# Interleaving the emission of neighbouring SSD chunks, with the SiLU of z and the state update moved into the chunk's loop

## The chip, the cores and the metric

The kernel runs on all eight cores of one Trainium2 chip. Each core takes one of the eight prompt sequences (2048 rows) and 16 of the 128 sample sequences (8 rows each, 128 rows in all). The cores exchange nothing. The time is that of the slowest core, in microseconds (us).

## The reference

One layer of a hybrid decoder, x of width 1024. With h = RMSNorm(x), one projection `w_in` (1024 x 12320) gives the inputs of three branches and their gates:

```
y_pool = pool_mixer(u) * silu(z_pool)
xs, B, C = split(silu(causal_dwconv(xbc)))         # 32 heads x 64, 4 groups x 128 states
y_ssm = ssd_scan(xs, dt, A, B, C, h0) + D * xs     # chunks of 128 rows
y_ssd = rmsnorm(y_ssm * silu(z_ssd))
y_att = mem_attention(q, k, v) * silu(z_att)
x_out = x + (sum of sigmoid(gate_b) * (y_b @ W_b)) @ w_out
```

The scan works in chunks of 128 rows. With acs the cumulated sum of dt * A in a chunk, each chunk computes for every head (L is exp of the differences of acs under the diagonal):

```
y_diag = (C B^T * L) @ (x dt)
y_off  = (C @ h_prev) * exp(acs)
h      = h_prev * exp(acs_end) + B^T @ (x dt exp(acs_end - acs))
```

Outputs are y for both parts, the new pooling, convolution and SSD states, and the memory keys and values of the prompt.

## The kernel before, in words

The program goes through five tiles in turn: four prompt tiles of 512 rows (four chunks of 128 each) and one sample tile of 128 rows (one chunk). Each tile runs the same stages: norm and transpose into `hT`, pooling branch, attention branch, SSD branch, output projection. Ahead of the first tile stands the projection of the memory's keys and values. Weights come in slabs of 1024 x 512 (float32 in HBM, bf16 on chip) through a ring of four buffers; GpSimd's queue issues their DMAs, SyncE's queue those of x.

The order on each engine is the order in which the Python code emits operations: `P.op` appends to one list per engine, and every engine works its list in that order. Dependencies are tracked by buffer name and turned into semaphore waits. A wait stops all that stands behind it in the same list. A buffer placed over the memory of older ones inherits waits on all their readers and writers (`claim`). Reads of a PSUM bank count as writes of it, so two engines read one bank one after the other.

In the SSD stage, `chunk(j)` is a generator that emits one chunk in three parts:
- the head: cumulated sums through TensorE, small copies and Exps, `xdt` = x dt and `xdd` = x dt decay (two VectorE multiplies of 128x2048), `CBm` = C B^T under the mask, and for z four groups of eight matmuls (`tmm`) with the SiLU into `szs`;
- the loop over eight half-groups `hb` of four heads, two for each of four groups. `stage1(hb)` is twelve matmuls into a bank of the ring `trr` (banks 3 and 4), four Exps into `E` on ScalarE, and one VectorE operation that makes `MT`. `stage2(hb)` is four matmuls of `MT` and `xdt`. `stage1(hb + 1)` is emitted ahead of `stage2(hb)`. After every second half-group, one matmul with `hst_b` gives y_off, and five VectorE operations put `yv` together; the first is called t1 below, the last multiplies with the SiLU of z;
- the tail: for four groups a matmul, two VectorE operations that update the state `hst`, and its copy `hst_b` on ScalarE; then the sum of squares of `yv` (`rstd_of`: Square on ScalarE, a small VectorE step, Ln and Exp), the scaled `yn`, two times eight transposes and two VectorE operations that write `ysT`.

The driver at the end of the stage runs the first part of chunk 0, then for each chunk its loop, the head of the next, and its tail. Lines 372 and 375 in the profile are the helpers of all matmuls and transposes, 385 and 401 those of ScalarE, 388, 392, 397 and 403 those of VectorE, 136 the DMAs. `gate_proj` follows the scan, with the scratch rings `gt` and `tmpm`. The option `pool_eng` is not set: all that it names runs on VectorE.

## Time and profile before

| | us |
|---|---|
| median of 2 runs | 3405.34 (3393.31 to 3417.36) |
| the profiled execution | 3396.52 |
| its span, on the slowest core (core 1) | 3395.0 |
| spans of all cores | 3358.8 to 3395.0 |
| TensorE busy, matmuls | 2026.4 (60%) |
| VectorE busy | 1374.9 (40%) |
| ScalarE busy | 1091.3 (32%) |
| GpSimd busy | 237.7 (7%) |

The span runs from the first to the last instruction of the slowest core; the execution's own time has 1.5 us around it. Busy times are averages over stages that differ. The mean granted clock of TensorE is between 0.711 and 0.716 of full speed on all cores.

### The profile page before, as it was taken

What the parts mean: (1) busy time and instruction counts of PE and PEld (TensorE: products, weight loads), DVE (VectorE), ACT (ScalarE), POOL (GpSimd) and SP (SyncE); (2) the same over time, 40 slices, a digit from 0 to 9 for tenths busy, and PEclk for the clock granted to TensorE, in tenths of its full rate; (3) what the DMA queues carried; (4) which work ended last, traced back from release to release, by engine and by line L of the source; (5) the groups of instructions that cost most, each with busy time, mean ns of one, the idle gap of its engine ahead of it and who ended that gap; (6) DMA issues with size and microseconds to landing.
All of it is one profiled execution on the core that took longest, in us unless ns stands there. A gap on an engine that the chain in (4) does not pass through costs nothing.

```text
span 3395.0 us, 34327 instructions; the slowest of 8 cores (3358.8 to 3395.0 us)
## 1 busy us (share of the span) xinstructions
PE 2026.4 (60%) x10647; PEld 1011.2 (30%) x10647; DVE 1374.9 (40%) x2553; ACT 1091.3 (32%) x2066; POOL 237.7 (7%) x279
## 2 busy tenths in 40 slices
PE   2486566566764666586647565866556744445454
PEld 1233223223331332233223232332223333333332
DVE  1423455624144564242446543334466330024553
ACT  1223444312334433123444422224434212223332
POOL 1000000000000000000000000100000012111010
PEclk8787765597887666787875577977665876566556
DMA  5874420447753004674620336834103487695657
GB/s 86 132 99 48 53 25 1 81 72 127 100 75 48 3 10 79 122 106 63 88 38 1 50 69 129 120 46 68 26 1 50 106 141 114 105 150 99 192 162 131
DMA packets 220931, 272.78 MB, mean 80 GB/s; under 512 B 11984, under 2 KB 191184, under 8 KB 220688
## 3 DMA queue, kind: packets, MB, share of 16 engines
q0 software_dynamic: 203552, 228.93, 43.4%
q1 hardware_dynamic: 17200, 41.65, 4.2%
q8 instruction: 89, 1.46, 0.2%
q14 instruction: 90, 0.74, 0.1%
HBM read 440.60 MB, written 30.51 MB: 139 GB/s over the span
## 4 chain that ended last, share of the span: by engine, by line
PE 32%; DVE 25%; ACT 16%; DMA 14%; issue 11%; DVEq 1%; ACTq 0%; POOL 0%; SPq 0%; POOLq 0%
PE psb L372 28%; DVE cacc L397 7%; DVE t L388 5%; PE psb L375 3%; ACT cacc L385 3%; ACT E L385 2%; DMA slab<-w_so 2%; DMA xt<-xp 2%; ACT junk L385 2%; ACT cext L401 2%; DMA h0n<-sts 1%; DVE hf L397 1%; DVE hst L388 1%; ACT L385 1%; DMA Kb<-ck 1%
## 5 line engine op out<-in xcount | busy, mean ns | idle before, releaser
L372 PE MATMUL psb<-hT,slab 128*128 128x512 bf16 (+1 forms) x2880 | 659.8, 388 | 64.2 <-DMA slab<-w_in 51.7
L372 PEld LDWEIGHTS psb<-hT,slab 128*128 128x128 bf16 x2880 | 289.9, 110 | 376.5 <-issue 162.7
L397 DVE SCALAR_TENSOR_TENSOR cacc<-cext,cwT,cacc 128x512 f32<-128x512 f32 (+1 forms) x360 | 242.3, 673 | 129.2 <-ACT cacc L385 102.7
L385 ACT ACTIVATE E<-psb,ssd_small 128x128 f32<-128x128 f32 x544 | 199.4, 367 | 265.0 <-PE psb L372 179.7
L372 PE MATMUL psb<-slab,hT 128*128 128x512 bf16 (+1 forms) x1080 | 258.1, 400 | 10.2 <-DMA slab<-w_in 3.9
L136 POOL DMA_DIRECT2D slab<-w_in x125 | 109.7, 881 | 1983.6 <-PE psb L372 1904.8
L372 PE MATMUL psb<-abf,ident_b 32*128 32x128 bf16 x1088 | 207.9, 291 | 7.5 <-DVE ysT L388 7.5
L385 ACT ACT_TABLE_LOAD x85 | 109.1, 1283 | 253.7 <-PE psb L372 161.1
L385 ACT ACTIVATE gt<-psb 128x512 f32<-128x512 f32 (+1 forms) x120 | 64.0, 533 | 378.1 <-PE psb L372 377.9
L388 DVE TENSOR_TENSOR tmpm<-psb,gt 128x512 f32<-128x512 f32 (+1 forms) x80 | 49.0, 612 | 295.8 <-PE psb L372 276.8
L372 PE MATMUL psb<-ysT,slab 128*128 128x512 bf16 (+1 forms) x640 | 137.1, 371 | 49.5 <-DMA slab<-w_so 48.2
L397 DVE SCALAR_TENSOR_TENSOR MT<-E,CBm 128x512 bf16<-128x512 f32 x136 | 93.9, 690 | 167.1 <-ACT E L385 167.1
L372 PEld LDWEIGHTS psb<-slab,hT 128*128 128x128 bf16 x1080 | 106.8, 108 | 146.3 <-issue 64.7
L372 PE MATMUL psb<-maskb_p,ident_b 128*128 128x128 bf16 x512 | 144.6, 283 | 0.0
L375 PE MATMUL psb<-ident_f,xn 128*128 128x128 f32 x152 | 36.9, 424 | 166.3 <-DVE xn L392 166.3
L375 PE MATMUL psb<-ident_b,yn 128*128 128x128 bf16 x272 | 31.7, 308 | 174.9 <-DVE yn L392 174.9
L375 PE MATMUL psb<-ident_b,xc 128*128 128x128 bf16 x272 | 33.6, 250 | 171.7 <-ACT xs_tm L401 140.8
L372 PE MATMUL psb<-xdt,MT 128*128 128x64 bf16 x544 | 53.0, 238 | 115.1 <-DVE MT L397 115.1
L745 DVE TENSOR_REDUCE ast<-psb 128x2 f32<-128x512 f32 x34 | 23.5, 692 | 221.0 <-PE psb L372 137.6
L385 ACT ACTIVATE xc<-cacc 128x512 bf16<-128x512 f32 (+1 forms) x80 | 45.2, 565 | 182.8 <-DVE cext L403 169.6
L397 DVE SCALAR_TENSOR_TENSOR hf<-h0n,cdN,psb 128x128 f32<-128x128 f32 x256 | 88.8, 347 | 28.7 <-DVE hf L397 8.3
L403 DVE COPY chist<-cext 128x3 f32<-128x3 f32 x96 | 17.8, 186 | 198.5 <-ACT cext L401 198.5
(206 smaller groups left out, 3017.0 us busy)
## 6 DMA issues: line engine op xcount, KB each, us to landing
slab<-w_in POOLq DMA_DIRECT2D x120, 1024.0 KB, 14.1
slab<-w_so POOLq DMA_DIRECT2D x20, 1024.0 KB, 16.6
ssm_s<-hf POOLq DMA_DIRECT2D x16, 1024.0 KB, 9.3
slab<-w_po POOLq DMA_DIRECT2D x10, 1024.0 KB, 10.5
slab<-w_ao POOLq DMA_DIRECT2D x10, 1024.0 KB, 17.8
slab<-w_o POOLq DMA_DIRECT2D x10, 1024.0 KB, 12.9
xt<-xp SPq DMA_DIRECT2D x16, 512.0 KB, 3.9
xr<-xp SPq DMA_DIRECT2D x16, 512.0 KB, 7.5
```

Source lines behind the costliest of these rows:

```text
L136: o = Op(eng, lambda e: e.dma_start(out=out, in_=in_), is_dma=True)
L372: P.op("pe", lambda e: e.matmul(out, lhsT=lhsT, rhs=rhs, start=start, stop=stop), reads, writes)
L375: P.op("pe", lambda e: e.transpose(out, in_, ident), reads, writes)
L385: P.op("act", lambda e: e.activation(out=out, in_=in_, func=func, **kw), reads, writes)
L388: P.op(eng, lambda e: e.tensor_tensor(out=out, in0=in0, in1=in1, op=op), reads, writes)
L397: P.op(eng, lambda e: e.scalar_tensor_tensor(out=out, in0=in0, scalar=scalar, in1=in1, op0=op0, op1=op1), reads, writes)
L401: P.op("act", lambda e: e.activation(out=out, in_=in_, func=AF.Copy), reads, writes)
L403: P.op(eng, lambda e: e.tensor_copy(out=out, in_=in_), reads, writes)
L745: P.op("dve", (lambda o_, i_: (lambda e: e.tensor_reduce(out=o_, in_=i_, axis=AX.X, op=ALU.max)))(a_.a(hb * 2, [1, 2]), pf[bs[hb]].a(0, [2 ...
```

## The change

In prompt tiles, the chunk generator now yields after each piece of the head (four pieces, "H" and "HB"), after each half-group ("B", and "BT" for the last) and after each piece of the tail ("T", three). The driver emits, for each half-group of chunk j, one piece of the tail of chunk j-1 and one piece of the head of chunk j+1, as long as there are any. The z matmuls and their SiLU move from the head into the loop, one group at a time, ahead of the y_off matmul; they write `szg`. The state update moves from the tail into the loop, behind `yv` of the same group. Banks come from new rings: `mm_loc` (0, 1, 2, 7) for z, y_off, the state and C B^T, `byd_ring` (5, 6) for y_diag. `CBm` and `yv` get two buffers. `gt` and `tmpm` of the gate stage are placed behind the scan, over its scratch. In prompt tiles `xt` and `xn` of the norm are placed 72 KB into the arena instead of at its start. In the sample tile the order of operations stays as it was.

```diff
@@ -561,6 +561,8 @@
             return Ring([(al(name, cols, dtype, bn=(name, i)), AB((name, i))) for i in range(n)])
 
         phase()
+        if prm:
+            sb.ptr = ARENA0_P + 72 * 1024
         xts = [(al("xt", 1024, F32, bn=("xt", i_)), al("xn", 1024, F32, bn=("xn", i_))) for i_ in range(2)]
         for j in range(NCH):
             xt_, xn_ = xts[j % 2]
...
@@ -797,8 +799,6 @@
         BT = al("BT", 4 * TS, BF16)
         CT = al("CT", 4 * TS, BF16)
         ysT = al("ysT", 16 * TS, BF16)
-        gts = ring_alloc("gt", TS, F32, 2)
-        tmps = ring_alloc("tmpm", TS, F32, 2)
         SUB0 = sb.mark()
         cexts = ring_alloc("cext", NS * W3, F32, 4)
         caccs = ring_alloc("cacc", TS, F32, 3)
...
-        CBms = ring_alloc("CBm", 512, F32, 1)
-        szss = ring_alloc("szs", 2048, F32, 1)
+        CBms = ring_alloc("CBm", 512, F32, 2 if prm else 1)
+        szss = ring_alloc("szs", 2048, F32, 1) if not prm else None
+        szgs = ring_alloc("szg", 512, F32, 2) if prm else None
         Es = ring_alloc("E", 512, F32, 2)
         MTs = ring_alloc("MT", 512, BF16, 3)
         t1s = ring_alloc("t1", 512, F32, 2)
         t2s = ring_alloc("t2", 512, F32, 1)
-        ys = ring_alloc("yv", 2048, F32, 1)
+        ys = ring_alloc("yv", 2048, F32, 2 if prm else 1)
         yns = ring_alloc("yn", 2048, BF16, 1)
...
+
+        mm_loc = Ring([0, 1, 2, 7]) if prm else mmr
+        byd_ring = Ring([5, 6]) if prm else None
+
+        def tmm_loc(sl_, slb_, j_, ring_):
+            b_ = ring_.next()
+            for k in range(8):
+                mm(pf[b_].a(0), hT.a(k * 512 + j_ * 128, [1, 128]), sl_.a(k * 512, [1, 512]), k == 0, k == 7, [slb_, "hT"], [PS(b_)])
+            return b_
 
...
+            yield "H"
             xdt, xdtb = xdts.next()
+            tt("dve", xdt.a(0, [64, 32], [1, 64]), xs_tm.a(j * 2048, [64, 32], [1, 64]), dtv.a(j * 32, [1, 32], [0, 64]), ALU.mult,
+               [AB("xs_tm"), AB("dtv")], [xdtb])
+            yield "H"
             xdd, xddb = xdds.next()
-            tt(cfg.get("pool_eng", "dve"), xdt.a(0, [64, 32], [1, 64]), xs_tm.a(j * 2048, [64, 32], [1, 64]), dtv.a(j * 32, [1, 32], [0, 64]), ALU.mult,
-               [AB("xs_tm"), AB("dtv")], [xdtb])
-            tt(cfg.get("pool_eng", "dve"), xdd.a(0, [64, 32], [1, 64]), xs_tm.a(j * 2048, [64, 32], [1, 64]), sm_.a(6 * 32, [1, 32], [0, 64]), ALU.mult,
+            tt("dve", xdd.a(0, [64, 32], [1, 64]), xs_tm.a(j * 2048, [64, 32], [1, 64]), sm_.a(6 * 32, [1, 32], [0, 64]), ALU.mult,
                [AB("xs_tm"), smb], [xddb])
-            bc = auxr.next()
+            yield "H"
+            bc = mm_loc.next() if prm else auxr.next()
             for g in range(4):
                 mm(pf[bc].a(g * 128, [1, 128]), BT.a(g * TS + j * 128, [1, 128]), CT.a(g * TS + j * 128, [1, 128]), True, True,
                    [AB("BT"), AB("CT")], [PS(bc)])
             CBm, CBmb = CBms.next()
             tt("dve", CBm.a(0, [128, 4], [1, 128]), pf[bc].a(0, [128, 4], [1, 128]), tri.a(0, [0, 4], [1, 128]), ALU.mult,
                [PS(bc), trib], [CBmb])
-            szs, szsb = szss.next()
-            for cb in range(4):
-                b = tmm(zsl[cb][0], zsl[cb][1], j)
-                act(szs.a(cb * 512, [1, 512]), pf[b].a(0), AF.Silu, [PS(b)], [szsb])
-            yield
+            if not prm:
+                szs, szsb = szss.next()
+                for cb in range(4):
+                    b = tmm(zsl[cb][0], zsl[cb][1], j)
+                    act(szs.a(cb * 512, [1, 512]), pf[b].a(0), AF.Silu, [PS(b)], [szsb])
...
+            yield "HB"
             yv, yvb = ys.next()
-            POOLE = cfg.get("pool_eng", "dve")
+            if prm:
+                bcd = trr.next()
+                mm(pf[bcd].a(0, [1, 32]), ident_f.a(127, [0, 128]), etot, True, True, ["ident_f", smb], [PS(bcd)])
+                cp("dve", cdv, pf[bcd].a(0, [1, 32]), [PS(bcd)], [smb])
...
-                    byd = auxr.next() if prm else st_ring.next()
+                    byd = byd_ring.next() if prm else st_ring.next()
                 stage2(hb, pend[0], pend[1], byd)
                 pend = nxt
                 if hb % 2 == 0:
+                    yield "B"
                     continue
                 if prm:
-                    byo = auxr.next()
+                    szg, szgb = szgs.next()
+                    bz = tmm_loc(zsl[g][0], zsl[g][1], j, mm_loc)
+                    act(szg.a(0), pf[bz].a(0), AF.Silu, [PS(bz)], [szgb])
+                    szv = szg.a(0)
+                    byo = mm_loc.next()
                     mm(pf[byo].a(0), CT.a(g * TS + j * 128, [1, 128]), hst_b.a(g * 512, [1, 512]), True, True, [AB("CT"), "hst_b"], [PS(byo)])
...
-                    bs_ = auxr.next()
+                tt("dve", yv.a(g * 512, [1, 512]), t1.a(0), szv, ALU.mult, [t1b, szgb], [yvb])
+                if prm:
+                    bs_ = mm_loc.next()
                     mm(pf[bs_].a(0), B_tm.a(j * 512 + g * 128, [1, 128]), xdd.a(g * 512, [1, 512]), True, True, [AB("B_tm"), xddb], [PS(bs_)])
                     t2, t2b = t2s.next()
-                    tt(POOLE, t2.a(0, [64, 8], [1, 64]), hst.a(g * 512, [64, 8], [1, 64]), sm_.a(7 * 32 + g * 8, [1, 8], [0, 64]), ALU.mult,
+                    tt("dve", t2.a(0, [64, 8], [1, 64]), hst.a(g * 512, [64, 8], [1, 64]), sm_.a(7 * 32 + g * 8, [1, 8], [0, 64]), ALU.mult,
                        ["hst", smb], [t2b])
                     tt("dve", hst.a(g * 512, [1, 512]), t2.a(0), pf[bs_].a(0), ALU.add, [t2b, PS(bs_)], ["hst"])
                     cp("act", hst_b.a(g * 512, [1, 512]), hst.a(g * 512, [1, 512]), ["hst"], ["hst_b"])
+                yield ("B" if hb < 7 else "BT")
             r_, rb_ = rstd_of(yv.a(0), yvb, 2048)
             yn, ynb = yns.next()
-            ts(POOLE, yn.a(0), yv.a(0), r_, None, ALU.mult, None, [yvb, rb_], [ynb])
+            ts("dve", yn.a(0), yv.a(0), r_, None, ALU.mult, None, [yvb, rb_], [ynb])
+            yield "T"
             for half in range(2):
...
+                yield "T"
+
+        def step(g_):
+            try:
+                return next(g_)
+            except StopIteration:
+                return None
+
         gens = [chunk(j) for j in range(NCH)]
-        next(gens[0])
+        while step(gens[0]) != "HB":
+            pass
+        head_done = [True] + [False] * (NCH - 1)
         for j in range(NCH):
-            next(gens[j])
+            while True:
+                r = step(gens[j])
+                if j > 0:
+                    step(gens[j - 1])
+                if j + 1 < NCH and not head_done[j + 1]:
+                    if step(gens[j + 1]) == "HB":
+                        head_done[j + 1] = True
+                if r == "BT":
+                    break
+            if j > 0:
+                while step(gens[j - 1]) is not None:
+                    pass
             if j + 1 < NCH:
-                next(gens[j + 1])
-            for _ in gens[j]:
-                pass
+                while not head_done[j + 1]:
+                    if step(gens[j + 1]) == "HB":
+                        head_done[j + 1] = True
+        while step(gens[NCH - 1]) is not None:
+            pass
+        sb.reset(SUB0)
+        gts = ring_alloc("gt", TS, F32, 2)
+        tmps = ring_alloc("tmpm", TS, F32, 2)
```

The parts left out set `POOLE` to "dve" where it stood, and give the sample tile `szs` and its bank as before.

## Rows read from the trace of the kernel before

**Rows 1.** The page, part 1: busy time of each engine over the span.
```profile
PE 2026.4 (60%) x10647; PEld 1011.2 (30%) x10647; DVE 1374.9 (40%) x2553; ACT 1091.3 (32%) x2066; POOL 237.7 (7%) x279
```

**Rows 2.** The chunk's main loop, and where the TensorE clock rises. Columns: busy us per engine.
```profile
core 1: us, PE busy (x) PEld busy (x) DVE busy (x) ACT busy (x) POOL busy (x), PEclk, DMA share, GB/s
...
523.00:552.00 29.00, 22.91 (x135) 10.71 (x134) 18.47 (x28) 11.76 (x32) 0.00 (x0) 0.50 0.00 1
...
552.00:553.00 1.00, 1.00 (x5) 0.46 (x4) 0.50 (x4) 0.20 (x1) 0.00 (x0) 0.73 0.00 0
```

**Rows 3.** Timeline of VectorE: start us, us, then the wait before it.
```profile
455.17 0.19 DVE L403 COPY ssd_small<-psb 128x32 f32<-128x32 f32 x1 [3.27 <-PE psb L372]
...
524.85 0.69 DVE L397 SCALAR_TENSOR_TENSOR MT<-E,CBm 128x512 bf16<-128x512 f32 x1 [2.90 <-ACT E L385]
...
546.68 0.68 DVE L397 SCALAR_TENSOR_TENSOR MT<-E,CBm 128x512 bf16<-128x512 f32 x1
548.41 0.69 DVE L388 TENSOR_TENSOR t<-psb,ssd_small 128x512 f32<-128x512 f32 x1 [1.05 <-PE psb L372]
...
551.40 0.69 DVE L388 TENSOR_TENSOR yv<-t,szs 128x512 f32<-128x512 f32 x1
552.01 0.18 DVE L403 COPY ssd_small<-psb 128x32 f32<-128x32 f32 x1
...
554.78 2.27 DVE L388 TENSOR_TENSOR xdt<-xs_tm,dtv 128x2048 bf16<-128x2048 bf16 x1
...
559.18 0.67 DVE L388 TENSOR_TENSOR CBm<-psb,tri_p 128x512 f32<-128x512 f32 x1
...
565.03 0.69 DVE L388 TENSOR_TENSOR t<-hst,ssd_small 128x512 f32<-128x512 f32 x1
565.90 0.69 DVE L388 TENSOR_TENSOR hst<-t,psb 128x512 f32<-128x512 f32 x1 [0.17 <-DVE t L388]
...
571.43 1.29 DVE L392 TENSOR_SCALAR yn<-yv,st 128x2048 bf16<-128x2048 f32 x1 [1.97 <-ACT st L385]
...
579.51 0.69 DVE L397 SCALAR_TENSOR_TENSOR MT<-E,CBm 128x512 bf16<-128x512 f32 x1 [2.90 <-ACT E L385]
...
671.97 1.28 DVE L392 TENSOR_SCALAR yn<-yv,st 128x2048 bf16<-128x2048 f32 x1 [0.70 <-ACT st L385]
...
675.92 1.23 DVE L388 TENSOR_TENSOR ysT<-psb,snwT 128x1024 bf16<-128x1024 bf16 x1 [0.17 <-DVE ysT L388]
```

**Rows 4.** Timeline of ScalarE, chunks 0 and 1 of prompt tile 0.
```profile
463.31 0.60 ACT L385 ACTIVATE szs<-psb 128x512 f32<-128x512 f32 x1 [1.13 <-PE psb L372]
...
553.78 0.27 ACT L401 ACTIVATE acsT<-psb 32x128 f32<-32x128 f32 x1
554.06 1.28 ACT L385 ACT_TABLE_LOAD   x1
...
566.68 0.63 ACT L401 ACTIVATE hst_b<-hst 128x512 bf16<-128x512 f32 x1 [1.03 <-DVE hst L388]
567.22 1.89 ACT L385 ACTIVATE junk<-yv 128x2048 bf16<-128x2048 f32 x1
...
577.66 1.75 ACT L385 ACTIVATE E<-psb,ssd_small 128x128 f32<-128x128 f32 x4 [6.33 <-PE psb L372]
```

**Rows 5.** The page, part 5: ScalarE's table loads in the whole program.
```profile
L385 ACT ACT_TABLE_LOAD x85 | 109.1, 1283 | 253.7 <-PE psb L372 161.1
```

**Rows 6.** Timeline of TensorE, end of chunk 1's main loop.
```profile
547.51 0.37 PE L372 MATMUL psb<-xdt,MT 128*128 128x64 bf16 x4 [3.12 <-DVE MT L397]
547.69 0.61 PE L372 MATMUL psb<-hst_b,CT 128*128 128x512 bf16 x1
...
549.90 8.38 PE L372 MATMUL psb<-slab,hT 128*128 128x512 bf16 x32
```

**Rows 7.** The chain that ended last: one half-group's matmuls on TensorE.
```profile
525.69 2.55 PE psb L372 x16
```

**Rows 8.** Timeline at two tile starts: ScalarE at tile 1, VectorE at tile 0.
```profile
766.83 1.06 ACT L385 ACTIVATE junk<-xt 128x1024 bf16<-128x1024 f32 x1 [7.60 <-DMA xt<-xp]
...
91.58 0.75 DVE L392 TENSOR_SCALAR xn<-xt,st 128x1024 f32<-128x1024 f32 x1 [3.79 <-DMA mv_p<-kvf]
```

More of the change, by code:

```diff
@@ L1046, in chunk @@
                 if hb % 2 == 0:
+                    yield "B"
                     continue
                 if prm:
-                    byo = auxr.next()
+                    szg, szgb = szgs.next()
[3 more added lines that the diff above has]
+                    byo = mm_loc.next()
                     mm(pf[byo].a(0), CT.a(g * TS + j * 128, [1, 128]), hst_b.a(g * 512, [1, 512]), True, True, [AB("CT"), "hst_b"], [PS(byo)])
                 else:
+                    szv, szgb = szs.a(g * 512, [1, 512]), szsb
                     byo = yoff_banks[g]
@@ L1057, in chunk @@
                 tt("dve", t1.a(0), pf[byd].a(0), t1.a(0), ALU.add, [PS(byd), t1b], [t1b])
-                tt(POOLE, t2.a(0, [64, 8], [1, 64]), xs_tm.a(j * 2048 + g * 512, [64, 8], [1, 64]), D_bc.a(g * 8, [1, 8], [0, 64]), ALU.mult,
+                tt("dve", t2.a(0, [64, 8], [1, 64]), xs_tm.a(j * 2048 + g * 512, [64, 8], [1, 64]), D_bc.a(g * 8, [1, 8], [0, 64]), ALU.mult,
                    [AB("xs_tm"), "params"], [t2b])
                 tt("dve", t1.a(0), t1.a(0), t2.a(0), ALU.add, [t1b, t2b], [t1b])
-                tt("dve", yv.a(g * 512, [1, 512]), t1.a(0), szs.a(g * 512, [1, 512]), ALU.mult, [t1b, szsb], [yvb])
-            yield
-            if prm:
-                bcd = trr.next()
-                mm(pf[bcd].a(0, [1, 32]), ident_f.a(127, [0, 128]), etot, True, True, ["ident_f", smb], [PS(bcd)])
-                cp("dve", cdv, pf[bcd].a(0, [1, 32]), [PS(bcd)], [smb])
-                for g in range(4):
-                    bs_ = auxr.next()
+                tt("dve", yv.a(g * 512, [1, 512]), t1.a(0), szv, ALU.mult, [t1b, szgb], [yvb])
+                if prm:
+                    bs_ = mm_loc.next()
                     mm(pf[bs_].a(0), B_tm.a(j * 512 + g * 128, [1, 128]), xdd.a(g * 512, [1, 512]), True, True, [AB("B_tm"), xddb], [PS(bs_)])
                     t2, t2b = t2s.next()
-                    tt(POOLE, t2.a(0, [64, 8], [1, 64]), hst.a(g * 512, [64, 8], [1, 64]), sm_.a(7 * 32 + g * 8, [1, 8], [0, 64]), ALU.mult,
+                    tt("dve", t2.a(0, [64, 8], [1, 64]), hst.a(g * 512, [64, 8], [1, 64]), sm_.a(7 * 32 + g * 8, [1, 8], [0, 64]), ALU.mult,
                        ["hst", smb], [t2b])
```

## The prediction

> **What bounds the kernel now.** I began with the page's busy times [rows 1]: TensorE is 60% busy, VectorE 40%, ScalarE 32%. No engine is full, so time goes where queues wait for each other, and the stage that the diff touches has to be read alone. The busy times of stretches show it. In the main loop of a chunk [rows 2] TensorE has work for 22.9 of 29 us, at a granted clock of 0.50 (its 1.2 GHz level), and VectorE for 18.5. Next the timeline of VectorE [rows 3], because each chain of a chunk ends there. From the first MT of one chunk (524.85) to that of the next (579.51) are 54.66 us. From the first copy of chunk 0 (455.17) to the last ysT (675.92 + 1.23 = 677.15) the scan of a prompt tile takes 222.0 us. There are four such tiles.
>
> VectorE's own work in a chunk is 8 MT at 0.61, four output groups and state updates at 5.08 (below), the head's 2.77 + 2 × 2.20 + 0.6, yn 1.22 and two ysT at 1.17: some 36.6 us. So it now waits 18 us in a chunk. The change lays the head of the next chunk and the tail of the last into those waits. The question is whether new waits replace them.
>
> **The change, part by part.** No matmul, Exp or VectorE operation is added or dropped; the SiLU of z is done in four pieces either way. Three things matter: where the SiLU stands, where the state update stands, and where xt lies.
>
> *Table loads.* Exp and Silu are not in one table: the head's Exps end at 554.05 and a load of 1.28 us stands ahead of szs [rows 4]. Before, a chunk has two switches. After, each group has E, then SiLU, then E again: eight. That is 6 × 16 = 96 more loads beside the 85 of now [rows 5], 123 us of ScalarE. The loads ahead of SiLU are hidden: yv comes 2.99 us after t1 (548.41 to 551.40), and t1 itself follows the group's yoff matmul. The loads ahead of E are not, because of the next point.
>
> *State update in the loop.* ScalarE's queue becomes E(hb+1), SiLU, copy of hst_b, then E(hb+2). The copy waits for the last VectorE operation of the group, so the next Exps, and the MT behind them, wait too. I follow this loop through one group.
> - t1 to hst: t1 to yv 2.99, yv to the next operation 0.61, the product with hst to hst 0.87 [rows 3]: 4.47.
> - hst to the next MT: hst (565.90) to hst_b (566.68) 0.78, to the next on ScalarE 0.54, load 1.28, start of E to MT 1.85 (577.66 to 579.51) [rows 3, 4]: 4.45.
> - MT to t1: now 1.73 (546.68 to 548.41) [rows 3], with TensorE doing the four xdt matmuls and the yoff matmul [rows 6]. The change puts the eight z matmuls between these two. Eight take 0.60 + 1.13 = 1.73 in the burst at the high clock [rows 4]; at half the clock twice that, 3.44. So 5.17 or 3.45.
>
> A group is a closed loop of 14.09 us at the low clock, and four are 56.4. To this come two places where more queues up. At group 0, MT(1) and then the previous tail's Square and Exp stand ahead: MT(1) at 1.7, yn at 4.5 (Square to yn is 4.21 less a load of 1.28, which the trace has at that place, hence 2.93 [rows 3, 4]), the head from 5.7, its acsT at 1.77 within it, E(2) at 7.8, MT(2) at 9.6, t1 at 10.2. That is 5.0 more than 5.17. At group 1 the PSUM bank of the bias matmuls is free only after E(3), so one half-group of matmuls, 2.55 [rows 7], comes between MT(3) and the z matmuls: 1.5 more than 5.17. Together **62.8 us for a chunk against 54.66**.
>
> Where does the neighbours' work go? ysT and xdt (3.4) fill the 3.84 after group 0, and the second ysT and xdd lie under the wait at group 1. CBm alone (0.6) is left for the gap after group 1. After groups 2 and 3 nothing is left: the head has four steps and the loop eight, so 3.8 us of VectorE's queue stand open twice, and t1 waits once more behind the z matmuls of each.
>
> *A tile.* Head before the first MT: 2.77 + 1.28 + 4.4 + 0.6 = 9.1, since the z matmuls are out of it. First chunk without a tail: 60.6 (62.8 less 0.7 and 1.5). Two full: 125.6. Last to its hst: t1 of group 0 already at 7.8, then 3 × 14.09 + 1.5 + 4.47 = 56.0. Then the tail that nothing covers: 4.25 from the trace's last hst to yn, the load of 1.28 that is needed now, and 5.18 to the end of ysT (671.97 to 677.15) [rows 3]: 10.7. Sum 262.0, that is **40.0 more per tile, 160 for four** at the low clock.
>
> *Clock.* Both ends are in the trace. The loop ran at 0.50 throughout [rows 2]. The z burst, behind work that began at 547.51 [rows 6], was released only within the stretch 552 to 553, which shows 0.73 [rows 2]. After the change bursts of some 4.7 us stand between waits of 4 to 7 us in groups 2 and 3, which is nearer to the low case. Around groups 0 and 1 TensorE works nearly without a stop, so I take group 1 at the high clock: 1.72 × 16 = 27 less. All low 160, taken 132, all high (three groups; group 0 is bound by ScalarE) 160 − 1.72 × 48 = 77.
>
> *xt at 72 KB.* The next tile's xt no longer shares memory with the last buffers of the tile before. ScalarE's wait of 7.60 at tile 1 [rows 8] goes, and its like at tiles 2 and 3; late next is the third xt load, which waits for xn as before. At tile 0 the 3.79 wait for the store of mv_p goes. The sample tile is not moved. Gain 3 × 7.6 + 3.8 = 27; bounds 0 (another load is late) and 40.
>
> *gt and tmpm* after the scan reuse dead buffers: nothing, covered by the tail. The gate's slabs are freed group by group in the last chunk instead of in its head. The last that the first half needs is freed at group 2, about 25 us before the gate stage, so this costs nothing.
>
> Sum: the profiled execution, 3396.5 (its span 3395.0 and 1.5 around it), + 132 − 27 = **3502**. The median of the two runs lies 9 above that execution; I don't correct for it. All low gives 3530, all high 3447.
>
> The Trainium skill ("ScalarE: Activation LUTs", Table sets) says to batch activations by table set; the change does the opposite, and the rows give the price used above.
>
> **Rivals.**
> 1. *The clock comes up in every group*: 3447, no change within 2%. For it: the z matmuls are spread, and they are what released the clock before. Against: 4 us of waiting in front of each. 0.20. With it I put 0.06 for waits that swap one for one (3370 to 3440).
> 2. *Faster: the Exps run ahead.* Were the next E finished by the time hst is written, the waits of VectorE after the groups (0.5 + 3.3 + 3.8 + 3.8 = 11.4) would go: 182 less, so 3320, and 3265 with the high clock as well. It decides at one point: whether E(hb+2) starts before or after the hst_b copy. For it: ScalarE is 40% busy in the loop (11.8 of 29 [rows 2]). Against: the queue's order in the code. 0.13.
> 3. *A switch costs more than its load.* Were ScalarE drained before each load, the four exposed ones would grow; the row shows a load starting 0.01 us after the copy ahead of it, so little speaks for it. 0.03. The same page ("What ACT_TABLE_LOAD costs") gives 1.38 us of drain on top of 1.28. By it the sum would be 4 × 16 × 1.38 = 88 more, an estimate of 3590. The trace has the 1.28 and not the drain.
> 4. *The change does not do what it says*: not so, each yield is reached in the driver's loop; no chance of its own.
>
> **Chances.** A difference of 2% (68 us) is about what a measurement of this kernel tells from none. My forecast (3475 to 3540) has 0.58. Slower by over 2%: 0.58 + 0.03 = 0.61; within 2%: 0.26; faster: 0.13. The range leaves out rival 2 and the drain: 3400 to 3540.
>
> **What would show it.** The table loads rise to about 181. MT(0) to MT(0) of the middle chunks is about 61 to 63 us. VectorE waits some 3.8 us for E ahead of the MT after groups 2 and 3, and ScalarE's E follows hst_b. MT to t1 is about 5.2 us in groups 2 and 3, at a clock of 0.50. ScalarE's wait for xt at tiles 1 to 3 is gone. I am wrong if the period is under 55 us, if E runs ahead of hst_b, or if the clock is at 1.0 in the loop.

## The result and the profile after

The changed kernel takes 3523.64 us (median of 11 runs, 3519.37 to 3571.79); the kernel before, on the same chip, 3409.98 (10 runs). The ratio is **1.0352 [1.0308, 1.0395]**: slower by 3.5%, some 120 us. Some executions show one die (four of the eight cores) at a lower clock and are longer, like the one of 3571.79, with 0.70 to 0.71 on one die and 0.72 on the other; all ratios here compare executions without that, so they are not quotients of these medians. Predicted was 3502 (3400 to 3540). The profiled execution took 3522.36 us, its span is 3520.7 on core 6, and the mean granted clock is 0.721 to 0.726 on all cores.

Page of after, part 1, answering to [rows 1], and ScalarE's table loads of part 5, answering to [rows 5] (count, then busy us and mean ns, then idle time before them):

```profile
PE 2014.5 (57%) x10488; PEld 1018.2 (29%) x10647; DVE 1372.6 (39%) x2553; ACT 1209.6 (34%) x2162; POOL 238.4 (7%) x279
...
L385 ACT ACT_TABLE_LOAD x181 | 232.2, 1283 | 410.2 <-PE psb L372 318.0
```

VectorE does the same work as before (1372.6 us against 1374.9). ScalarE is busy 118.3 more; its 96 added table loads alone are 123.1: 85 have become 181. ScalarE is busy for 34% of the span all the same, so the 120 us are no engine's work but waits, of which a load can be a part. The list of waits of after, whole program (us in total, times, longest):

```profile
PE psb L372 <- DVE MT L397: 297.5, 57, 8.5
...
DVE MT L397 <- ACT E L385: 263.3, 129, 4.3
...
ACT hst_b L401 <- DVE hst L388: 196.6, 52, 4.2
...
DVE t L388 <- PE psb L372: 128.8, 56, 4.5
```

The same lines before: TensorE waited 115.1 for MT, VectorE 167.1 for E, ScalarE 117.9 for hst. TensorE waits for VectorE, VectorE for ScalarE, ScalarE for VectorE: three queues in one circle. The timeline of VectorE, one full chunk of prompt tile 0, from its first MT to that of the next chunk; it answers to [rows 3]:

```profile
514.32 0.69 DVE L397 SCALAR_TENSOR_TENSOR MT<-E,CBm 128x512 bf16<-128x512 f32 x1 [3.84 <-ACT E L385]
...
528.72 0.69 DVE L388 TENSOR_TENSOR hst<-t,psb 128x512 f32<-128x512 f32 x1 [0.17 <-DVE t L388]
...
533.35 0.69 DVE L397 SCALAR_TENSOR_TENSOR MT<-E,CBm 128x512 bf16<-128x512 f32 x1 [0.61 <-ACT E L385]
...
543.71 0.69 DVE L388 TENSOR_TENSOR hst<-t,psb 128x512 f32<-128x512 f32 x1 [0.17 <-DVE t L388]
544.31 0.69 DVE L388 TENSOR_TENSOR CBm<-psb,tri_p 128x512 f32<-128x512 f32 x1
548.33 0.69 DVE L397 SCALAR_TENSOR_TENSOR MT<-E,CBm 128x512 bf16<-128x512 f32 x1 [3.34 <-ACT E L385]
...
552.95 0.69 DVE L388 TENSOR_TENSOR t<-psb,ssd_small 128x512 f32<-128x512 f32 x1 [2.28 <-PE psb L372]
...
557.40 0.69 DVE L388 TENSOR_TENSOR hst<-t,psb 128x512 f32<-128x512 f32 x1 [0.17 <-DVE t L388]
562.02 0.69 DVE L397 SCALAR_TENSOR_TENSOR MT<-E,CBm 128x512 bf16<-128x512 f32 x1 [3.94 <-ACT E L385]
566.62 0.69 DVE L388 TENSOR_TENSOR t<-psb,ssd_small 128x512 f32<-128x512 f32 x1 [3.90 <-PE psb L372]
...
571.07 0.69 DVE L388 TENSOR_TENSOR hst<-t,psb 128x512 f32<-128x512 f32 x1 [0.17 <-DVE t L388]
...
575.70 0.69 DVE L397 SCALAR_TENSOR_TENSOR MT<-E,CBm 128x512 bf16<-128x512 f32 x1 [3.84 <-ACT E L385]
```

The chunk takes 61.38 us where it took 54.66. Each group walks one circle: hst to MT, MT to t1, t1 to hst (t1 is the row `t<-psb,ssd_small`). After group 0 the neighbours' ysT and xdt fill the wait (0.61 is left). After group 1 only CBm is there; after groups 2 and 3 nothing is. What VectorE waits for stands in ScalarE's timeline, the same chunk, answering to [rows 4]:

```profile
505.00 1.28 ACT L385 ACT_TABLE_LOAD   x1 [4.39 <-PE psb L372]
506.29 0.60 ACT L385 ACTIVATE szg<-psb 128x512 f32<-128x512 f32 x1
510.52 0.63 ACT L401 ACTIVATE hst_b<-hst 128x512 bf16<-128x512 f32 x1 [3.64 <-DVE ssd_small L403]
511.17 1.28 ACT L385 ACT_TABLE_LOAD   x1
512.47 3.39 ACT L385 ACTIVATE E<-psb,ssd_small 128x128 f32<-128x128 f32 x8
```

ScalarE stands idle 3.64 us at the hst_b copy while the next eight Exps are queued behind it; then come copy, load, Exps. The row names `ssd_small`, a small VectorE copy that ends last; but the copy to hst_b starts 0.14 us after the end of hst (509.69 + 0.69) here as in groups 2 and 3, where the rows name hst. This is the queue order that the prediction followed. TensorE in group 3, answering to [rows 6]:

```profile
562.86 0.37 PE L372 MATMUL psb<-xdt,MT 128*128 128x64 bf16 x4 [8.19 <-DVE MT L397]
563.05 3.25 PE L372 MATMUL psb<-slab,hT 128*128 128x512 bf16 x8
566.13 0.38 PE L372 MATMUL psb<-hst_b,CT 128*128 128x512 bf16 x1
```

### The profile page after: what moved, and what is told of

It reads as the page before. It is cut to its first block, busy times and chain, and to the rows that moved or that the text cites. A ratio compares the mean times of both kernels' runs of the same rounds, so it can differ in the third digit from the quotient of the medians.

```text
span 3520.7 us, 34144 instructions; the slowest of 8 cores (3488.6 to 3520.7 us)
## 1 busy us (share of the span) xinstructions
PE 2014.5 (57%) x10488; PEld 1018.2 (29%) x10647; DVE 1372.6 (39%) x2553; ACT 1209.6 (34%) x2162; POOL 238.4 (7%) x279
## 3 DMA queue, kind: packets, MB, share of 16 engines
q8 instruction: 89, 1.46, 0.2%
## 4 chain that ended last, share of the span: by engine, by line
PE 32%; DVE 25%; ACT 18%; DMA 12%; issue 11%; DVEq 1%; ACTq 1%; POOL 0%; POOLq 0%; SPq 0%
PE psb L372 29%; DVE cacc L397 7%; DVE t L388 6%; ACT E L385 3%; ACT L385 3%; PE psb L375 3%; ACT cacc L385 3%; DMA slab<-w_so 2%; DMA slab<-w_in 2%; ACT cext L401 2%; ACT junk L385 1%; DMA h0n<-sts 1%; DVE hf L397 1%; DMA slab<-w_o 1%; DVE yv L388 1%
## 5 line engine op out<-in xcount | busy, mean ns | idle before, releaser
L372 PE MATMUL psb<-slab,hT 128*128 128x512 bf16 (+1 forms) x1026 | 314.0, 466 | 25.0 <-issue 9.6
L372 PE MATMUL psb<-abf,ident_b 32*128 32x128 bf16 x1088 | 178.3, 253 | 77.6 <-DVE ssd_small L403 52.0
L372 PEld LDWEIGHTS psb<-slab,hT 128*128 128x128 bf16 x1080 | 118.2, 123 | 179.9 <-issue 139.5
L372 PE MATMUL psb<-maskb_p,ident_b 128*128 128x128 bf16 x512 | 129.4, 253 | 0.0
L401 ACT ACTIVATE hst_b<-hst 128x512 bf16<-128x512 f32 x64 | 40.3, 629 | 240.5 <-DVE hst L388 196.6
L372 PEld LDWEIGHTS psb<-xdt,MT 128*128 128x128 bf16 x544 | 34.2, 114 | 304.5 <-issue 304.5
L372 PEld LDWEIGHTS psb<-abf,ident_b 32*128 32x128 bf16 x1088 | 63.6, 98 | 142.4 <-issue 101.9
## 6 DMA issues: line engine op xcount, KB each, us to landing
slab<-w_so POOLq DMA_DIRECT2D x20, 1024.0 KB, 10.6
```

The costliest lines, as they stand in the source:

```text
L372: P.op("pe", lambda e: e.matmul(out, lhsT=lhsT, rhs=rhs, start=start, stop=stop), reads, writes)
L401: P.op("act", lambda e: e.activation(out=out, in_=in_, func=AF.Copy), reads, writes)
```

## The experiments

Twelve kernels ran. To put them side by side I read two numbers off each trace, both in prompt tile 0 on the slowest core: the scan (first small copy of chunk 0 to the end of the last ysT) and the period of a middle chunk (chunk 1 to 2, first MT to first MT). "By the scan" is four times the difference of the scan from before's 222.0, less 33 for the tile starts (worked out below). It agrees with the ratio within 7 us for every kernel but z_in_conv, which adds work outside the scan. The two kernels with no_switch in their name leave out the SiLU of z.

| kernel | scan | period | ratio to before | ratio x 3405 | by the scan |
|---|---|---|---|---|---|
| before | 222.0 | 54.66 | | | |
| after | 258.5 | 61.38 | 1.0352 [1.0308, 1.0395] | +120 | +113 |
| no_switch | 241.1 | 56.6 | 1.0117 [1.0068, 1.0166] | +40 | +43 |
| z_loop_only | 236.3 | 54.9 | 1.0076 [1.0046, 1.0106] | +26 | +24 |
| z_early | 236.4 | 55.9 | 1.0054 [1.0013, 1.0095] | +18 | +25 |
| hstb_late | 231.2 | 55.0 | 1.0015 [0.9973, 1.0057] | +5 | +4 |
| decay_trr | 228.9 | 53.7 | 0.9989 [0.9955, 1.0023] | -4 | -5 |
| hstb_late_cdv | 227.5 | 53.7 | 0.9973 [0.9943, 1.0003] | -9 | -11 |
| xt_alone | | 54.7 | 0.9926 [0.9878, 0.9975] | -25 | |
| interleave_only | 220.6 | 53.0 | 0.9877 [0.9828, 0.9925] | -42 | -39 |
| loop_open_trr | 199.7 | 48.0 | 0.9646 [0.9596, 0.9696] | -121 | -122 |
| loop_open_no_switch | 196.9 | 47.3 | 0.9618 [0.9569, 0.9668] | -130 | -133 |
| loop_open | 191.5 | 46.4 | 0.9561 [0.9506, 0.9617] | -149 | -155 |
| z_in_conv | 182.9 | 43.4 | 0.9548 [0.9515, 0.9581] | -154 | -189 |

### Which part of the change costs

Interleave only: z back in the head, the state update back behind the loop. To make room, the SiLU's result is kept as bf16, in two buffers, and MT has two buffers in place of three (that line is not shown); the rest of the change is kept.

```diff
-                szgs = ring_alloc("szg", 512, F32, 2) if prm else None
+                szss = ring_alloc("szs", 2048, BF16 if prm else F32, 2 if prm else 1)
...
+            for cb in range(4):
+                b = tmm_loc(zsl[cb][0], zsl[cb][1], j, mm_loc)
+                act(szs.a(cb * 512, [1, 512]), pf[b].a(0), AF.Silu, [PS(b)], [szsb])
...
-                if prm:
+                if prm and hb == 7:
+                  for g in range(4):
```

> The changed kernel's driver and yields, but z (matmuls and SiLU) is back in the head, in its last piece, and the state update is back behind the loop. To fit, the SiLU result is bf16 and MT has two buffers, not three. Theory: the interleaving itself does no harm. VectorE's waits in the loop are filled by ysT, xdt and xdd; the burst of 32 z matmuls now stands in the loop and costs up to 9 us of waiting once in a chunk. Period 48 to 54 us against 54.7 before and 61.4 after; time about 3330 (3270 to 3400). Rival (the interleaving of neighbours in in-order queues is what slows): 3450 or more.

Measured 0.9877 [0.9828, 0.9925], 42 us less than before (expected 75). In VectorE's timeline one long wait a chunk is left, at the z burst in the head:

```profile
547.70 0.69 DVE L397 SCALAR_TENSOR_TENSOR MT<-E,CBm 128x512 bf16<-128x512 f32 x1 [6.76 <-ACT E L385]
```

The scan is 1.4 us shorter per tile, so the gain is nearly all in the tile starts. Interleaving by itself, in this form, is worth next to nothing, and costs nothing. The fourth corner of the square, z in the loop but the state update behind it:

```diff
@@ against the changed kernel @@
-                if prm:
+                if prm and hb == 7:
+                  for g in range(4):
                     bs_ = mm_loc.next()
```

> The changed kernel with one of its two moves undone: the state update stands behind the loop again (four groups after the last half-group), z stays in the loop. Same 181 table loads. With interleave_only (neither move) and the changed kernel (both) this splits the loss. Theory (closed loop): without the copy in ScalarE's queue the next E waits only for the SiLU, which follows z and not VectorE, so there is no long wait after the groups; left are the z matmuls between MT and t1 in groups 1 to 3, about 3 us each, against the one wait of 7.8 us for the burst in interleave_only. Period 53.0 - 7.8 + 9 + 1.5 = about 56, time about 3405 (3380 to 3440). Rival (the table loads alone make the loss): 3480 or more, as the loads are all still there.

Measured 1.0076 [1.0046, 1.0106], inside the range expected and some 20 us above its centre. So from 0.9877 (neither) the z move takes it to 1.0076, 2.0%, and the state update in the loop to 1.0352, another 2.8%, **with the same 181 table loads**. So the second step is not the number of loads. That it is the copy in ScalarE's queue, and not the matmul or the two VectorE operations that moved with it, is shown by hstb_late below, which moves the copies alone.

The rest of the change, xt at 72 KB, added to the kernel before:

```diff
         phase()
+        if prm:
+            sb.ptr = ARENA0_P + 72 * 1024
```

> The kernel before with only xt and xn of the prompt tiles placed 72 KB into the arena. Theory: the trace of the changed kernel shows 6.8 us less from the last Square of tile 0 to the first pext of tile 1, and 11.0 less up to the first pext of tile 0, so 3 x 6.8 + 11 = 31 us less than the kernel before, a ratio of 0.991. The prediction had 27. Rival (what is won at a tile's start is lost at the next wait for a slab): ratio 0.998 to 1.000.

Measured 0.9926 [0.9878, 0.9975]: 25 us less, between 9 and 42 (expected 31).

### Cutting the circle

If the circle is real, each cut must take its own wait away and leave the others. First MT to t1: the z matmuls and their SiLU one step earlier, ahead of the xdt matmuls.

```diff
                 nxt = stage1(hb + 1) if hb < 7 else None
+                if prm and hb % 2 == 1:
+                    szg, szgb = szgs.next()
+                    bz = tmm_loc(zsl[g][0], zsl[g][1], j, mm_loc)
+                    act(szg.a(0), pf[bz].a(0), AF.Silu, [PS(bz)], [szgb])
...
```

The same three lines are taken out where they stood.

> The changed kernel, with one thing moved: in each odd half-group the eight z matmuls (and the SiLU) are emitted ahead of the four xdt matmuls that wait for MT, not behind them. Theory (closed loop of a group: t1 to hst, hst to MT, MT to t1): MT to t1 in groups 2 and 3 falls from 4.5 to about 1.7 us; group 0 is bound by ScalarE and group 1 by the PSUM bank, so they stay. Period of a chunk 61.4 - 5.6 = 55.8, time about 3523 - 90 = 3433. Rival (the interleaved order itself, or the table loads, make the kernel slow): nothing changes, 3510 to 3530.

Measured 1.0054 [1.0013, 1.0095]; the 3433 expected are 1.0085 of before's 3404, inside the interval. VectorE in group 3:

```profile
551.45 0.69 DVE L397 SCALAR_TENSOR_TENSOR MT<-E,CBm 128x512 bf16<-128x512 f32 x1 [3.94 <-ACT E L385]
553.25 0.69 DVE L388 TENSOR_TENSOR t<-psb,ssd_small 128x512 f32<-128x512 f32 x1 [1.10 <-PE psb L372]
```

The wait of t1 fell from 3.90 to 1.10, that of MT stayed at 3.94 to the digit. The t1 wait of group 2 fell from 2.28 to none; the other waits for E kept their size as well.

Then hst to MT: the four hst_b copies behind the first eight Exps of the next chunk.

```diff
                 nxt = stage1(hb + 1) if hb < 7 else None
+                if prm and hb == 0 and j > 0:
+                    copy_state()
...
-                    cp("act", hst_b.a(g * 512, [1, 512]), hst.a(g * 512, [1, 512]), ["hst"], ["hst_b"])
```

`copy_state()` emits the four copies; in the last chunk they stand at its end.

> The changed kernel, with one thing moved: the four copies to hst_b are emitted in the next chunk behind its first eight Exps (in the last chunk at its end), so no Exp stands behind a copy that waits for the state. The table loads stay at about 181. Theory (closed loop): the waits of VectorE for E after the groups (0.6 + 3.3 + 3.9 + 3.8 = 11.6 us a chunk) go, the copies now delay the tail's Square by some 2 us: 9.6 x 16 = 154 less, about 3370 (3340 to 3400), faster than the kernel before. Rival (ScalarE's 96 more table loads are the cost by themselves, 123 us): still there, 3490 to 3530. Rival (the z matmuls between MT and t1 bound the loop alone): 3480 to 3530.

Measured 1.0015 [0.9973, 1.0057], about 40 us short of what I expected, and still 115 us less than the changed kernel with only the copies moved. VectorE at groups 2 and 3, then ScalarE at the end of the chunk:

```profile
546.24 0.69 DVE L388 TENSOR_TENSOR hst<-t,psb 128x512 f32<-128x512 f32 x1 [0.17 <-DVE t L388]
546.84 0.68 DVE L397 SCALAR_TENSOR_TENSOR MT<-E,CBm 128x512 bf16<-128x512 f32 x1
551.78 0.69 DVE L388 TENSOR_TENSOR t<-psb,ssd_small 128x512 f32<-128x512 f32 x1 [4.26 <-PE psb L372]
...
556.24 0.69 DVE L388 TENSOR_TENSOR hst<-t,psb 128x512 f32<-128x512 f32 x1 [0.17 <-DVE t L388]
556.84 0.18 DVE L403 COPY ssd_small<-psb 128x32 f32<-128x32 f32 x1
560.30 0.69 DVE L397 SCALAR_TENSOR_TENSOR MT<-E,CBm 128x512 bf16<-128x512 f32 x1 [3.28 <-ACT E L385]
```

```profile
557.16 1.28 ACT L385 ACT_TABLE_LOAD   x1 [3.73 <-DVE ssd_small L403]
```

After groups 0 to 2 no MT waits for E any more (after group 2 it stands right behind hst): that cut works, though the wait of t1 in group 3 is 4.26 where it was 3.90. At the chunk's end it does not work, and the ScalarE row names another culprit: the Exps of the next chunk wait for a 0.18 us copy into `ssd_small`. It is the decay vector `cdv`, emitted at the start of the loop in `sm_`; it shares one small buffer with the bias that the Exps read, and it stands in VectorE's queue behind the whole of the last group. The wait of 3.28 at twelve chunk boundaries, three in each tile, is 39 us, the size of what was missing. Dependencies go by buffer name, so this is a wait for data that the Exps do not use. I had not seen it in the code.

So the same kernel with the decay matmul and copy at the end of the head:

```diff
+            if prm:
+                bcd = mm_loc.next()
+                mm(pf[bcd].a(0, [1, 32]), ident_f.a(127, [0, 128]), etot, True, True, ["ident_f", smb], [PS(bcd)])
+                cp("dve", cdv, pf[bcd].a(0, [1, 32]), [PS(bcd)], [smb])
...
```

The same lines, with `trr.next()`, are taken out at the start of the loop.

> hstb_late, and the broadcast of the chunk's decay (one matmul and the small copy into ssd_small) emitted at the end of the head instead of the start of the loop. In hstb_late VectorE still waited 3.28 us for the first E of a chunk and 3.88 for the Square: every E reads ssd_small, and that copy was its last writer, in VectorE's queue behind the last state update. Theory: the copy was what held E(0); with it early E(0) and E(1) run during group 3, and the period falls from 55.0 by 4.7 to about 50.3, time about 3335 (3320 to 3360). Rival (E(0) is held by its table load or by the PSUM banks): 3395 to 3410.

Measured 0.9973 [0.9943, 1.0003], far less than expected. The wait at the chunk's end is gone, but the scan fell by 3.7 us only (231.2 to 227.5). TensorE of this kernel:

```profile
528.29 0.38 PE L372 MATMUL psb<-ssd_small,ident_f 128*128 128x32 f32 x2 [1.46 <-ACT szg L385]
```

The decay matmul now waits 1.46 us for its bank of `mm_loc`, which the SiLU still reads, and all of TensorE's queue with it. The two traces part the balance of a middle chunk, 54.97 and 53.68 us: from the last hst to the first MT 3.36 less (4.06 to 0.70), group 2 from hst to hst 2.01 more (10.37 to 12.38; its first MT now waits 1.39 for E, where it waited for nothing), group 3 0.34 more, the rest 0.28 less. So more than half of the gain was lost behind the bank wait. To take the bank wait away I took the bank from the ring `trr`:

```diff
-                bcd = mm_loc.next()
+                bcd = trr.next()
```

> hstb_late_cdv with the decay matmul in a bank of the ring trr instead of mm_loc. In hstb_late_cdv the first E came right after the last state update, as expected, but the decay matmul waited 1.46 us on TensorE for the SiLU that read its mm_loc bank, and MT(5) and the z matmuls behind it came later. Theory: this new wait ate most of the expected gain; without it the period falls from 54.0 to about 51.5, time about 3350 (3335 to 3370). Rival (the gain is lost to TensorE's lower clock, not to that wait): 3385 to 3400.

> loop_open with the decay matmul in a bank of trr. Theory: the waits of 1.3 and 1.5 us for E after CBm shrink, period from 46.0 to about 44, time about 3220 (3205 to 3240). Rival (those waits are the table load itself): 3245 to 3255.

Both expectations fell. decay_trr measured 0.9989 [0.9955, 1.0023], no better than hstb_late_cdv, and loop_open_trr (the same edit of loop_open, below) 0.9646 [0.9596, 0.9696], slower than loop_open's 0.9561 [0.9506, 0.9617] by 0.9%. Those two intervals overlap a little; the scans of the traces, 199.7 and 191.5, say the same, 33 us in four tiles. TensorE and VectorE of loop_open_trr:

```profile
533.05 0.36 PE L372 MATMUL psb<-abf,ident_b 32*128 32x128 bf16 x2 [3.84 <-DVE ssd_small L403]
```

```profile
532.72 0.18 DVE L403 COPY ssd_small<-psb 128x32 f32<-128x32 f32 x1
532.82 0.68 DVE L397 SCALAR_TENSOR_TENSOR MT<-E,CBm 128x512 bf16<-128x512 f32 x1
537.20 0.69 DVE L397 SCALAR_TENSOR_TENSOR MT<-E,CBm 128x512 bf16<-128x512 f32 x1 [3.70 <-ACT E L385]
```

A `trr` bank is needed by the bias matmuls of the next half-group, and it comes free only with the decay copy, which stands behind group 1's VectorE work. A wait of 1.3 us (loop_open) or 1.5 (hstb_late_cdv) was traded for one of 3.8. A bank that is free of both was not tried.

### The table loads by themselves

The SiLU of z replaced by a copy, in the changed kernel and in loop_open_trr: 128 loads fewer in each.

```diff
-                    act(szg.a(0), pf[bz].a(0), AF.Silu, [PS(bz)], [szgb])
+                    act(szg.a(0), pf[bz].a(0), AF.Copy, [PS(bz)], [szgb])
```

> The changed kernel with a plain copy in place of the SiLU of z in the prompt tiles: SiLU is left out there, so that ScalarE never switches tables in the loop (about 55 loads instead of 181). Theory (closed loop): a load of 1.28 us goes from hst to MT in groups 1 to 3, 0.6 after group 0, 1.3 in the tail of a tile: 4.4 x 16 + 5 = 76 less, about 3447. Rival (the loads are the whole loss): 123 less or more, 3400 and below. Rival (they are hidden): 3510 to 3530.

> loop_open_trr with a plain copy in place of the SiLU of z in the prompt tiles (the SiLU is left out). In the changed kernel the same edit was worth 80 us. Theory: with no closed loop the 128 loads less are mostly hidden behind VectorE, and the edit is worth 15 to 40 us: 3185 to 3205. Rival (a load costs its 1.28 us wherever it stands): 128 x 1.28 = 164 less, 3060 to 3100.

In the changed kernel it is worth 0.0235 of the time (1.0352 to 1.0117), 80 us or 0.62 a load, as expected (76). In loop_open_trr it is worth 0.0028 (0.9646 to 0.9618): 10 us, less than the 15 to 40 expected. The intervals of these two overlap, but the executions, on one chip, do not (3284.46 to 3292.95 and 3275.37 to 3283.11), so the edit is worth between 1 and 18 us there. By the two ratios the same 128 loads cost eight times as much where they lie on the circle.

### All cuts at once

z early, decay in the head, and each group's hst_b copy just ahead of its use in the next chunk, instead of behind its hst:

```diff
                 nxt = stage1(hb + 1) if hb < 7 else None
+                if prm and hb % 2 == 0:
+                    cp("act", hst_b.a(g * 512, [1, 512]), hst.a(g * 512, [1, 512]), ["hst"], ["hst_b"])
+                if prm and hb % 2 == 1:
+                    szg, szgb = szgs.next()
+                    bz = tmm_loc(zsl[g][0], zsl[g][1], j, mm_loc)
+                    act(szg.a(0), pf[bz].a(0), AF.Silu, [PS(bz)], [szgb])
...
```

The decay lines are those of hstb_late_cdv, with the bank from `mm_loc`.

> The changed kernel with all three openings of the loop: z matmuls ahead of the xdt matmuls, each hst_b copy emitted in the next chunk just ahead of its use (after E(2g+1)), the decay copy in the head. The 181 table loads stay. Theory: no closed loop is left, VectorE's own 36.6 us plus 1.1 us of waiting for the yoff matmul in each group and some 2.5 for the Square give a period of about 43.5 (40 to 46), time about 3225 (3180 to 3270), although ScalarE does as many table loads as in the changed kernel. Rival (ScalarE's loads bound it): period at 50 or above, 3330 or more.

Measured **0.9561 [0.9506, 0.9617]**, 3247.52 us median, within the range expected; the period, 46.4, is just above the 40 to 46 expected. All 181 loads are still there. ScalarE and VectorE between groups 2 and 3 of a chunk:

```profile
532.25 1.75 ACT L385 ACTIVATE E<-psb,ssd_small 128x128 f32<-128x128 f32 x4
534.49 0.63 ACT L401 ACTIVATE hst_b<-hst 128x512 bf16<-128x512 f32 x1 [0.50 <-DVE hst L388]
```

```profile
533.71 0.69 DVE L388 TENSOR_TENSOR hst<-t,psb 128x512 f32<-128x512 f32 x1 [0.17 <-DVE t L388]
534.32 0.68 DVE L397 SCALAR_TENSOR_TENSOR MT<-E,CBm 128x512 bf16<-128x512 f32 x1
535.98 0.69 DVE L388 TENSOR_TENSOR t<-psb,ssd_small 128x512 f32<-128x512 f32 x1 [0.97 <-PE psb L372]
```

The Exps stand ahead of hst now, MT follows hst at once, and t1 waits 0.97 instead of 3.90. The edits apart gave 29.8 (z_early: 1.0352 to 1.0054) and 37.9 thousandths (hstb_late_cdv), the whole 79.1, which is 11.4 more than their sum. That waits of one circle hide each other would do this, but it is not shown: loop_open also places the copies otherwise than hstb_late_cdv, and its clock is higher in places. TensorE's eight z matmuls of group 3 took 3.25 us in the changed kernel, and here:

```profile
530.82 1.89 PE L372 MATMUL psb<-slab,hT 128*128 128x512 bf16 x8
```

Last, loop_open with the z matmuls and SiLU of the whole tile moved to the convolution stage (results in bf16, MT in two buffers; the main edit is shown), so that no z and only one table switch is in the scan:

```diff
+                if prm and 1 <= s6 <= 4:
+                    bz = tmm(zs_[0], zs_[1], e4)
+                    zo_, zb_ = szt(e4, s6 - 1)
+                    act(zo_, pf[bz].a(0), AF.Silu, [PS(bz)], [zb_])
```

> As loop_open, but z of the whole tile (16 groups of eight matmuls and the SiLU, kept as bf16) is computed between the steps of the convolution stage, where VectorE bounds and TensorE and ScalarE have room; the scan has no z and no table switch but one. MT has two buffers. Theory: the scan is then at VectorE's 36.6 us plus about 5 of waits, 41 to 42; the convolution stage grows by 0 to 15 us a tile. Time about 3200 (3150 to 3260). Rival (ScalarE's queue in the convolution stage is as tight as VectorE's): 3260 or more, the gain given back there.

Measured 0.9548 [0.9515, 0.9581], 3252.42 us median, not to be told from loop_open. The period is 43.4 (expected 41 to 42), the scan 8.6 us a tile shorter than loop_open's, but the convolution stage grew. Busy times of z_in_conv in its convolution stage (columns as in [rows 2]), then VectorE's main wait there (us in total, times, longest):

```profile
332.90:470.30 137.40, 87.24 (x385) 36.83 (x382) 59.43 (x118) 62.87 (x104) 8.77 (x10) 0.82 0.62 94
...
DVE chist L403 <- ACT cext L401: 58.0, 23, 7.6
```

It takes 137.4 us against 126.8 in the changed kernel, 10.6 a tile; four times that is 42, and the table's two last columns differ by 35. VectorE's waits for ScalarE's copies `cext` are 58.0 there and 47.4 in the same stage of the changed kernel, 10.6 more, which is the whole growth: this is the rival written down for this run, that ScalarE's queue is as tight there as VectorE's. What in ScalarE's queue delays the copies, the SiLUs or the z matmuls ahead of them, no run isolates.

## Why the prediction was right

**The circle of a group** was the step that carried it, and it holds. Last two groups of the chunk shown, start to start: hst to MT 4.62 (predicted 4.45), MT to t1 4.62 and 4.60 (5.17), t1 to hst 4.45 (4.47); one group 13.7 us against 14.09. Group 1 took 14.99 (543.71 - 528.72) against 15.6, group 0 61.38 - 13.69 - 13.67 - 14.99 = 19.03 against 19.1. The chunk: 61.38, predicted 62.8 at the low clock and 61.1 at the value taken. That the second is so close is in part luck: at the value taken group 1 was forecast at 13.9 and took 1.1 more, while groups 2 and 3 took 0.4 less each.

**The place of the state update and of z.** Shown by cuts: z_early shortened the t1 waits (3.90 to 1.10) and left those of MT, hstb_late removed the MT waits after groups 0 to 2 and left those of t1.

**Table loads.** 181, as counted. Predicted was that those ahead of SiLU are hidden and those ahead of E are not; the 80 us of no_switch are close to 64 exposed loads of 1.283 each (82), and to the 76 of that run's expectation, which counts only 0.6 after group 0. The same 128 loads are worth 10 us when the circle is open.

**The clock** was mis-sized in its place. I took group 1 at the high level, which took 27 us off the sum, and groups 2 and 3 at the low one. TensorE's z matmuls of group 1 (seven of the eight are in the trace), then busy times and clock (the third column from the end) of after in group 1 and in group 3:

```profile
536.03 2.90 PE L372 MATMUL psb<-slab,hT 128*128 128x512 bf16 x7 [0.22 <-issue]
...
535.00:539.00 4.00, 3.78 (x17) 1.68 (x18) 3.07 (x3) 1.47 (x4) 0.00 (x0) 0.56 0.01 4
539.00:543.00 4.00, 3.71 (x34) 2.06 (x32) 3.44 (x6) 1.88 (x2) 0.00 (x0) 1.00 0.00 0
...
561.00:566.00 5.00, 3.14 (x12) 1.31 (x13) 0.69 (x1) 0.74 (x3) 0.00 (x0) 0.52 0.00 0
566.00:571.00 5.00, 2.37 (x18) 1.31 (x16) 3.97 (x6) 1.88 (x2) 0.00 (x0) 0.82 0.00 0
571.00:576.00 5.00, 2.21 (x12) 0.91 (x12) 1.09 (x3) 3.69 (x8) 0.00 (x0) 0.50 0.00 0
```

The clock does rise, but behind the z matmuls (1.00 in 539 to 543, 0.82 in 566 to 571), and it is back at 0.50, the 1.2 GHz level, after the next wait. The z matmuls themselves, 2.90 us for seven in group 1 and 3.25 for eight in group 3, ran nearly at the low level in both; 1.73 for eight is the high one. So group 1 did not have the high clock where I counted it: its MT to t1 is 5.90 (533.35 to 539.25), against 6.67 at the low level and 4.95 at the high one. From their start to that of the matmul with hst_b are 3.08, where I had 3.44, and from there to t1 0.49, where [rows 3, 6] have 0.72: hence 4.6 and not 5.17. Rival 1 (the clock up in every group, 3447) is refuted: in every group of tile 0 a z matmul takes 0.35 to 0.48 us, and 0.22 at the high level (1.73 for eight).

**A tile.** The scan of the four prompt tiles grew by 36.5, 37.1, 37.8 and 40.3 us: 152. I had 132, and 160 for the low clock. This is the term that was too small, by 20 us. In part it is the clock of group 1, as above. In part it is the head ahead of the first MT, for which I had 9.1 and which took 11.30 in tile 0 (444.37 to 455.67), some 9 us in four tiles. The head's own work did take 9.1 (444.37 to the start of the decay copy at 453.43), but then the first MT waits. ScalarE and VectorE of after:

```profile
453.75 1.75 ACT L385 ACTIVATE E<-psb,ssd_small 128x128 f32<-128x128 f32 x4 [6.05 <-DVE ssd_small L403]
...
455.67 0.69 DVE L397 SCALAR_TENSOR_TENSOR MT<-E,CBm 128x512 bf16<-128x512 f32 x1 [2.08 <-ACT E L385]
```

By these rows it is the decay copy again: the first Exps of the tile wait for it, and it stands behind xdt, xdd and CBm. No run tests this place: loop_open leaves the copy behind CBm, and its head takes 11.30 too.

**xt.** Predicted 3 x 7.6 + 3.8 = 27. From the last st of one tile to the first `pext` of the next, the changed kernel needs 6.8, 7.0 and 8.1 us less. ScalarE at the start of tile 1, answering to [rows 8]:

```profile
785.31 0.50 ACT L385 ACTIVATE st<-st 128x1 f32<-128x1 f32 x2 [0.35 <-DVE st L394]
785.72 1.04 ACT L385 ACTIVATE junk<-xt 128x1024 bf16<-128x1024 f32 x1
...
804.40 1.06 ACT L385 ACTIVATE junk<-xt 128x1024 bf16<-128x1024 f32 x1 [7.47 <-DMA xt<-xp]
```

The wait of 7.60 is gone and a later load waits, as said. At tile 0 the first `pext` comes 11.0 earlier (113.79 for 124.75), where I had 3.8; single cores stray there, the mean over all eight is 10.0 earlier. Sum 33, where I had 27. The interval of xt_alone's 25 (9 to 42) holds both values. 152 - 33 = 119 against the 120 of the ratio and the 105 of my sum: the two errors partly cancel.

**The rivals.** Rival 2 (the Exps run ahead, 3265 to 3320) failed at the point named: E stands behind hst_b. Its price was too good: hstb_late_cdv, where the Exps do run ahead, gained 129 us on the changed kernel (1.0352 to 0.9973) and not 182, since waits for TensorE came in their place; only with z early and each copy ahead of its use (loop_open) was it 3247.52. Rival 3 (a drain at each switch, 3590): the load starts 0.02 us after the copy ends (510.52 + 0.63 to 511.17) and the Exps 0.02 after the load. The Trainium skill ("ScalarE: Activation LUTs", What ACT_TABLE_LOAD costs) gives 1.38 us of drain on top of 1.28; this trace has the 1.28 and no drain. The Trainium skill's rule on the same page (Table sets) to batch activations by table set agrees with the 80 us of no_switch and hardly with the 10 of loop_open_no_switch. Rival 4: the interleaving was there (xdt, ysT, CBm stand between the MTs), so the change does what it says.

**What I missed** is the decay copy that ties Exps to what stands ahead of it in VectorE's queue. In the prediction it made the head of each tile too short and rival 2 too good (3.8 of its 11.4 us a chunk are the wait at the chunk's end, which that copy holds too); in the expectations it and the two bank waits cost most of the misses.

## What stays open

What in ScalarE's queue sets z_in_conv's longer convolution stage. Whether a bank free of both waits beats loop_open. How much of loop_open's gain beyond the two single edits is the place of the copies, how much the clock and how much the circle.

## What to carry to other kernels

Before moving an operation into a loop, write down each engine's queue around it and look for a circle: here one 0.63 us copy, placed right behind the operation it waits for and ahead of Exps that did not need it, cost 3.4% of the kernel (115 us came back in hstb_late, which moves it alone), and placed just ahead of its use, with the other cuts, it waited for hst 0.50 us (534.49 of loop_open) and no wait for E behind it was above 1.5 us. Interleaving fills waits only where the queue behind the wait has the work; alone it gave 1.4 us a tile. A table load, a bank or a small shared buffer has no price by itself: price it at its place in the circle.

## What the runs showed that I had not expected

- A 0.18 us copy into a small buffer shared by name held the next chunk's Exps for 3.73 us, and those of a tile's first chunk for 2.08 us of VectorE's time.
- Which PSUM ring one matmul of 32 columns takes its bank from moved the whole kernel by 0.9% (loop_open 0.9561, loop_open_trr 0.9646; the scan by 8.2 us a tile).
- In these traces ScalarE does not load its table while it waits for data: at 505.00 of after the load begins only when the wait of 4.39 for TensorE is over, and at 557.16 of hstb_late after 3.73.
- Bursts of TensorE between waits raised the clock behind them, when there was little left to speed up: 0.82 after the z matmuls of group 3, 0.50 again after the next wait.
